# A decoder block on 8 cores: order of the first loads and projections of its attention

**Profiler page.** One profiled execution on the slowest core, in us unless ns is written; L12 is line 12 of the kernel. 1 busy time (PEld: TensorE's weight loads), 2 busy tenths in 40 slices (PEclk: granted clock), 3 DMA queues, 4 the chain that ended last, 5 costly groups with the idle time before them and its releaser, 6 DMA issues. The chain is left out here.

```text
span 1782.2 us, 32082 instructions; the slowest of 8 cores (1768.3 to 1782.2 us)
## 1 busy us (share of the span) xinstructions
PE 1453.4 (82%) x10037; PEld 748.9 (42%) x10037; DVE 906.6 (51%) x1715; ACT 993.1 (56%) x1694; POOL 302.5 (17%) x300
## 2 busy tenths in 40 slices
PE   3988989888995756656655379699999999998998
PEld 1444444444443322322322145354455555554443
DVE  3444333210002265565566557346988888884444
ACT  0246878899992355544545447344876666662111
POOL 1000000000003122232233200000024544441000
PEclk8999999996566878768767689899999999999999
DMA  9311100000003902003000076510333343332232
GB/s 151 55 25 25 26 1 2 2 2 2 1 2 48 172 19 48 1 1 48 1 1 1 15 165 148 101 25 14 130 107 54 55 65 55 59 54 66 105 109 107
DMA packets 27505, 91.96 MB, mean 52 GB/s; under 512 B 3304, under 2 KB 3816, under 8 KB 23760
## 3 DMA queue, kind: packets, MB, share of 16 engines
q0 software_dynamic: 17392, 52.96, 19.1%
q1 hardware_dynamic: 9952, 36.95, 6.0%
HBM read 126.08 MB, written 16.78 MB: 80 GB/s over the span
## 5 line engine op out<-in xcount | busy, mean ns | idle before, releaser
L486 ACT ACTIVATE sb_PT<-ps,sb_Bk 128x512 bf16<-128x512 f32 (+3 forms) x640 | 367.8, 659 | 105.8 <-PE ps L331 62.4
L1529 PE MATMUL ps<-at_XT,at_WU 128*128 128x413 bf16 (+1 forms) x1760 | 309.1, 338 | 0.9 <-DVE at_TA L1783 0.9
L1529 PEld LDWEIGHTS ps<-at_XT,at_WU 128*128 128x128 bf16 x1760 | 171.5, 98 | 137.4 <-issue 1.3
L350 PE MATMUL ps<-sb_V,sb_PT 128*128 128x65 bf16 x2368 | 163.2, 208 | 41.3 <-ACT sb_PT L486 20.2
L350 PEld LDWEIGHTS ps<-sb_V,sb_PT 128*128 128x128 bf16 x2368 | 121.8, 105 | 140.6 <-issue 108.6
L1783 DVE SCALAR_TENSOR_TENSOR at_TG<-ps,sb_pp,at_TG 128x411 f32<-128x411 f32 (+1 forms) x220 | 140.8, 640 | 50.9 <-ACT at_TG L1667 50.9
L1430 POOL TENSOR_TENSOR at_H<-at_TG,at_TA 128x411 bf16<-128x411 f32 (+1 forms) x110 | 116.4, 1058 | 252.8 <-ACT at_TG L1675 252.7
L1461 PE MATMUL ps<-at_WD,at_H 128*128 128x512 bf16 x704 | 154.9, 384 | 4.7 <-POOL at_H L1430 4.7
L1783 DVE SCALAR_TENSOR_TENSOR at_TA<-ps,sb_pp,at_TA 128x411 f32<-128x411 f32 (+1 forms) x220 | 139.8, 635 | 5.4 <-ACT at_TA L1667 5.4
L331 PE MATMUL ps<-sb_QT,sb_KT 64*128 64x512 bf16 (+3 forms) x640 | 136.6, 428 | 4.7 <-DVE sb_QT L598 3.4
L1667 ACT ACTIVATE at_TG<-ps,sb_pp 128x411 f32<-128x411 f32 (+1 forms) x110 | 76.3, 693 | 75.2 <-PE ps L1529 75.1
(11 more groups left out here) (232 smaller groups left out, 2112.1 us busy)
## 6 DMA issues: line engine op xcount, KB each, us to landing
at_WU<-wslab POOLq DMA_DIRECT2D x68, 256.0 KB, 4.6
sb_xb<-xP POOLq DMA_DIRECT2D x8, 1024.0 KB, 10.0
sb_x<-xP POOLq DMA_DIRECT2D x8, 1024.0 KB, 16.7
at_xin<-xn SPq DMA_DIRECT2D x16, 512.0 KB, 4.5
x2s<-at_X SPq DMA_DIRECT2D x16, 512.0 KB, 2.7
at_xo_in<-x2s SPq DMA_DIRECT2D x16, 512.0 KB, 4.1
out<-at_xo SPq DMA_DIRECT2D x16, 512.0 KB, 2.9
at_WD<-w_down POOLq DMA_DIRECT2D x22, 256.0 KB, 4.1
```

The lines of the kernel that those rows point to most:

```text
L350: mm = e.matmul(ps[4 + x][:, 65 * t:65 * t + 65], PT[pt_no[j, p, s, x] % 8][:, 128 * t - off:128 * t - off + 128], V1[:, kt, 2 * p + x, :] ...
L486: e.activation(out=PT[no % 8][:, 0:512 - off], in_=ps[sring.of.get((j, p, s, x), 0)][:, 0:512 - off], func=AF.Exp, scale=0.125, bias=Bk[j ...
L1529: mm = e.matmul(ps[k][:, 0:w], WU[n % 4][:, c, :], XT[:, c, 411 * j:411 * j + w], start=(c == 0), stop=(c == NCH - 1))
```

**Timings so far.**

| what | before |
|---|---|
| time, median of 3 | 1783.36 us |
| the profiled execution | 1783.84 us, span 1782.2 us on its slowest core (core 1) |
| spans of the 8 cores | 1768.3 to 1782.2 us |
| TensorE matmul busy | 1453.4 us, 82% |
| ScalarE busy | 993.1 us, 56% |
| VectorE busy | 906.6 us, 51% |
| granted TensorE clock, mean of core 1 | 0.882 |
| TensorE's waits in the first 100 us | 23.8 us for x blocks 0 and 1, 7.0 us for VectorE's copy of a key bank, 5.4 us for VectorE's scaling in PSUM |

**Reference program.**

```python
def reference(x, mem, ...):            # x (4, 4096, 1024) float32
    mix = _hybrid_mixer(x, ...)        # fox attention (8 heads of 64) and HGRN2 (4 heads), then w_out
    x = _layer_norm(ALPHA * x + mix)
    x = _layer_norm(ALPHA * x + _memory_cross_attention(x, mem, ...))
    return _layer_norm(ALPHA * x + _conv_ffn(x, ...))

# the part that matters here, from _hybrid_mixer and _forgetting_attention
fq, fk, fv, ff = x @ w_in[:, 0:512], x @ w_in[:, 512:1024], x @ w_in[:, 1024:1536], x @ w_in[:, 1536:1544]
log_f = log_sigmoid(ff + b_fox_f)      # one forget gate for each head and position
c = cumsum(log_f over positions)
logits = fq @ fk.T / 8 + c[query] - c[key]       # causal
out = softmax(logits) @ fv
```

**Modification.** In the first pair of blocks, the gate of block 1 is taken behind the keys and values of block 0, and both turns are taken behind the keys and values of block 1, ahead of the queries. The load of the value weights is issued before that of x block 1. The later pairs keep their order. Number and size of all instructions stay the same.

```diff
                 def parts(j):
-                    out = [("gate", 2 * j, 0), ("gate", 2 * j + 1, 0)]
+                    out = [("gate", 2 * j, 0)] + ([("gate", 2 * j + 1, 0)] if j else [])
                     for b in (2 * j, 2 * j + 1):
                         out += [("k", b, p) for p in range(4)]
                         out += [("v", b, t) for t in range(4)]
                         if b % 2 == 0:
-                            out += [("turn", b, 0), ("turn", b + 1, 0)]
+
+                            out += [("turn", b, 0), ("turn", b + 1, 0)] if j else [("gate", 1, 0)]
+                        elif j == 0:
+                            out += [("turn", 0, 0), ("turn", 1, 0)]
                     return out + [("q", 2 * j + 1, p) for p in range(4)]
...
                     e.dma_start(out=flat(WK), in_=winP[1]).then_inc(*wk_in())
+                    e.dma_start(out=flat(WV), in_=winP[2]).then_inc(*wv_in())
                     e.dma_start(out=flat(xb[1]), in_=xP[1]).then_inc(*x_in[1](1))
-                    e.dma_start(out=flat(WV), in_=winP[2]).then_inc(*wv_in())
                     e.dma_start(out=cst[:], in_=cst_d).then_inc(*cst_in())
```

**Effect.** New time over old: 0.9973, so close to no change.

The changed kernel takes 1778.81 us against 1783.78 us for the kernel before, medians of 11 runs each. The ratio is 0.9973, with a 95% interval from 0.9964 to 0.9983: 0.27% faster, or 4.8 us (0.0027 x 1783.8), with 3.0 to 6.4 us as the interval. The ratio leaves out the runs that fell in a slower state, 5% to 7% longer: one of the 11 before and two of the 11 after. The forecast was 1777 us.

The account below looks back on a forecast made before the run. TensorE was taken as bound by arrivals and VectorE, not its own rate, where the change acts. 13.8 + 1.8 - 9.1 = 6.5 us earlier into the first attention block; 1783.4 - 6.5 = 1777 us, between 1771 and 1784 us.

Parts of the forecast that it names:

- 13.8 us less work behind gate 1: First pair of blocks: values 0 and four key groups, two of 7 us, no longer lie behind gate 1; 13.8 us less.
- 1.8 us for a gate 1 at full clock: Gate 1 was to run at full clock, taking 1.8 instead of 3.6 us.
- 9.1 us by which gate 1 starts later: Gate 1 was to start at 36.4 us, behind keys and values of block 0, 9.1 us later than before.
- the 20.7 us estimated from two loads in 13.2 us: Start of the kernel: one one-megabyte load takes about 6.6 us, so key weights land and keys 0 start at 20.7 us.
- 8.8 us for 32 key matmuls that begin at half clock: Keys of block 0: first 3.7 us at half clock, so 32 matmuls take about 8.8 us, to 29.5 us.
- The stop that moves: TensorE's 7 us stop behind gate 1 is not removed but moves to block 1's keys, with the low clock behind it.
- nearly whole: From the first attention block on, work is the same in every stage, so the 6.5 us lead reaches the end nearly whole.
- The way to the other side: Long later stages: denser start lowers granted clock, 0.88 on the mean; losing half a per cent of the span gives 1786 us.

**Why the prediction was right.**

The forecast was 1777 us, with a range from 1771 to 1784 us and 98 in 100 for a time within 2% of before. The measured time is 1778.8 us, 0.27% below the 1783.8 us of before (interval 0.17% to 0.36%).

**The main cause.** In the kernel before, TensorE had nothing to do from the end of gate 0, at 17.6 us, until x block 1 landed at 27.3 us. After the change it puts 64 matmuls of block 0, its keys and values, ahead of gate 1, from 21.2 us on. The projections of the first pair of blocks are done at 70.8 us instead of 76.9 us (means of the 8 cores, read from the start of the halo queries, the first work behind them), and that lead of 6.1 us reaches the end but for about a microsecond: the kernel is 4.8 us faster, interval 3.0 to 6.4 us. It needs both parts of the change. With the new order of the list alone the values waited for their weights until 33.4 us, and the time was that of before (ratio 0.9998, 0.9988 to 1.0009). With the new order of the loads alone gate 1 waited for its block until 32.9 us, and the kernel was slower (1.0035, 1.0021 to 1.0048).

**The terms of the sum.** The prediction was 13.8 us less work behind gate 1, plus 1.8 us for a gate 1 at full clock, minus 9.1 us by which gate 1 starts later: 6.5 us. On the slowest cores of the two profiles gate 1 started 9.42 us later (36.74 against 27.32 us) and took 1.73 instead of 3.41 us until the keys followed. From the keys behind gate 1 to the halo queries the two cores took 45.85 us before and 31.94 us after, 13.9 us less. That makes 13.9 + 1.7 - 9.4 = 6.2 us, and the halo queries did begin 6.17 us earlier. The largest error, 0.3 us, lies in the start of gate 1: the key weights came 0.5 us later than the 20.7 us estimated from two loads in 13.2 us. The next term, 8.8 us for 32 key matmuls that begin at half clock, was measured as 8.75 us (8.59 us to the start of the values) on this core, and between 8.6 and 8.75 us on five of the 8 cores. On the other three it was 9.5 to 10.0 us: there the lower clock lasted longer than the 3.7 us that the prediction took from one core of the kernel before. Why it lasts longer on some cores was not tested.

**The stop that moves.** The prediction said that TensorE's stop of 7 us behind gate 1 is not removed but moves to the keys of block 1. It comes from VectorE, which takes the gate's scan and its two splits (8.0 us in both kernels) ahead of the first copy of a key bank, while TensorE has but two banks. It is there after the change, 7.13 us, in the keys of block 1. The Trainium skill's page "TensorE: Matmul & The Clock Gate", section "Architectural detail: the array is 16× 32×32, not 1× 128×128", calls VectorE's queue a strict FIFO; the trace agrees, as the copy stands behind the whole chain although its bank has been full since about 40 us and the copy begins at 48.4 us. When the second split was taken in pieces between later copies, the stop was 3.5 us, the lead at the halo queries 9.8 us, and the time 1772.7 us (ratio 0.9952, 0.9936 to 0.9968). So half of the stop that the change leaves, 3.6 of 7.1 us, could be had in the same way.

**Whether a lead at the start reaches the end.** The prediction took it to be passed on "nearly whole", by the argument that the later work is the same. Five kernels differ from that of before only in this start: the change, its list order alone, its load order alone, and the change with the second split spread or with the turns behind gate 1. With leads of 6.1, 1.3, -5.6, 9.8 and 4.4 us at the halo queries the time changed by -4.8, -0.4, +6.2, -8.6 and -3.7 us. Each lead lies within the interval of its time, and from the smallest to the largest 15.4 us of lead give 14.8 us of time. The lead can also be read midway: the first projection of the HGRN2 stage came at 579.4 us before (mean of the 8 cores), and 5.3, 0.8, -6.2, 10.9 and 4.4 us earlier in the five. In the time all five fall about 1 us short of their leads (0.6 to 1.3 us). All leads come from one execution of each kernel and are counted from the same one of the kernel before; one core of it started its halo queries at 79.1 us, the other seven between 76.1 and 77.1 us. Without that core the leads would be 0.3 us smaller, which explains a part; the rest was not settled.

**The way to the other side.** It was that a denser start would lower the granted clock of later stages. The mean clock of the profiled cores was 0.876 to 0.886 before and 0.882 to 0.886 after: nothing of it is seen.

**Where the turns went.** The place of the turns, the transposes of the two summed gates, behind the keys and values of block 1 is part of the lead: put right behind gate 1, they made TensorE stop for 10.6 us instead of 7.1 us and, in two short stops around the turns, 1.8 us, and the halo queries begin 1.6 us later. In the time, 0.9979 (0.9969 to 0.9990) against 0.9973, the difference is not resolved.

**What to carry to other kernels.**

At the start of a kernel that loads its inputs through one queue, write down when each load lands and what it lets run; an order of work that goes with the order of landing fills the waits, and only both orders together do it: here the loads alone cost 6 us and the work alone gained nothing that the time showed. A stop that comes from another engine's chain (here 8 us of VectorE work ahead of a bank's copy) survives such a reordering and only changes its place, so look for pieces of that chain that nothing needs soon and put them into the other engine's idle moments. A few microseconds gained at the start can be read from the start of the next phase, averaged over the cores, more sharply than from the total, and here they came out at the end.

**What the runs showed of the hardware.**

- TensorE's clock at the start is not the same on every core. In the changed kernel the 8 matmuls of gate 0 took 3.2 to 3.6 us on all 8 cores, against 1.89 us for those of gate 1. After a gap of 2.3 to 3.4 us the 32 key matmuls took 8.6 to 10.0 us, against 7.07 us at full clock. On cores 0, 2 and 5 they took 9.5 to 10.0 us, and these cores began their halo queries at 71.4 to 72.1 us, the other five at 69.6 to 70.5 us. That spread is as large as some effects looked for here. Whether the keys would run at full clock without the gap was not tested.
- The length of a gap alone does not tell whether the clock falls. With the list order alone the values waited for their weights on every core: behind 2.5 to 2.7 us on four cores they took 8.6 to 8.75 us, behind 3.5 and 3.6 us on two others 7.07 us at a clock of 1.00, and behind 3.8 and 5.1 us on the last two 9.8 us.
- The clock column can mislead at the very start: it stood at 1.00 during gate 0 and, on cores 0, 2 and 5, during the keys, while their matmuls took about 0.43 us each as at 0.50 in the windows later, and not 0.22 us.
- The cores of one execution differ more than the change is worth: in the profile after, the eight spans go from 1761.4 to 1775.8 us, and before from 1768.3 to 1782.2 us, while the starts of their halo queries differ by 2.6 and 3.0 us. The time is that of the slowest core, so a gain of 4.8 us is told with an interval of ±1.7 us over 9 and 10 runs.
- All 8 cores can hold the full clock together: in the profile before, from 1200 to 1600 us, each had a clock of 1.00 while its TensorE was busy 94% to 100% of every 100 us.
